# First expert's gate and up weights split ahead of the expert phase, in buffers shared with the output projection

## What was changed

The high and low buffers of the output projection move out of its phase and are shared with the gate and up weights of the experts; the down weights get buffers of their own. When the last product of the output projection is done, ScalarE writes the high halves of the first expert's eight gate and up slices into them, behind its work for the last tile. GpSimd makes the low halves of slices 0 to 3, behind its last pair of zero stores; the second pair of one-hot rows of the last tile is made by VectorE instead. The first expert's loads are no longer queued behind the tile loop but one at a time within it, from tile 4 on. In the expert phase the first expert's high halves and the low halves of slices 0 to 3 are counted as done at once, VectorE makes the other low halves (two gate pieces and two up pieces), and `rows_and_weights` moves from behind the first block to ahead of the first block's `x_low`. For the experts after the first nothing changes but the buffers' names.

```diff
@@ -1285,7 +1285,7 @@
 
 
 def project_out_and_route(nc, sem, K, x, norm_ffn, w_group, b_group, w_expert, b_expert, w_gu, w_down,
-                          w_stage, S, R):
+                          w_stage, w_hi, w_lo, S, R):
 
 
     x_v = x.rearrange("b (t p) d -> (b t) p d", p=P)
@@ -1298,8 +1298,6 @@
         def pb(name, shape):
             return ctx.enter_context(nc.psum_tensor(name, shape, F32))
 
-        w_hi = sb("wo_hi", [P, KC, D], F32R)
-        w_lo = sb("wo_lo", [P, KC, D], F32R)
         w_r = sb("w_router", [P, KC, NLG])
         b_r = sb("b_router", [P, NLG])
         nf = sb("norm_ffn_bc", [P, D])
@@ -1394,17 +1392,24 @@
                           allow_small_or_imprecise_dtypes=True).then_inc(made, 1)
                 pool.memset(zero[:, :], 0.0).then_inc(zero_made, 1)
                 pool.wait_ge(zero_made, 1)
-                with pool.Fori(0, NT) as tile:
-                    row = pool.snap((tile * 2 + NE) * P)
+
+                def clear(tile, row):
                     pool.wait_ge(y_turned, tile + 1)
                     for n in range(2):
                         pool.dma_start(S["ys"][bass.ds(row + n * P, P), :].rearrange("p (q d) -> p q d", q=4),
                                        zero[:, :].rearrange("p (o d) -> p o d", o=1).to_broadcast((P, 4, D // 4))
                                        ).then_inc(zeroed, 16)
+
+                with pool.Fori(0, NT - 1) as tile:
+                    clear(tile, pool.snap((tile * 2 + NE) * P))
                     pool.wait_ge(placed, tile + 1)
                     pool.tensor_tensor(tok1[:, :], tok[:, :], zero[:, 0:1], ALU.add)
                     pool.drain()
                     hots(pool, 1, tok1).then_inc(hot1_ready, 1)
+                clear(NT - 1, ((NT - 1) * 2 + NE) * P)
+                for k in range(KC // 2):
+                    pool.wait_ge(w_hid, KC + k + 1)
+                    pool.tensor_tensor(w_lo[:, k, :], w_stage[:, k, :], w_hi[:, k, :].bitcast(F32), ALU.subtract)
                 pool.wait_ge(zeroed, 32 * NT)
 
             @block.sync
@@ -1421,19 +1426,16 @@
                     sp.dma_start(nfT[:, :], norm_ffn.rearrange("l (c p) -> p (l c)", p=P)).then_inc(par, 16)
                     sp.dma_start(nf[:, :], norm_ffn.to_broadcast((P, D))).then_inc(par, 16)
 
-                def step(t, u):
-                    tile = sp.snap(t)
+                for t in range(2, NT):
+                    u, i = t % 2, t - 4
                     sp.wait_ge(y_turned, t - 1)
-                    sp.dma_start(y_in[u][:, :], S["y"][bass.ds(tile, 1)].rearrange("o p d -> (o p) d")).then_inc(y_sem[u], 16)
+                    sp.dma_start(y_in[u][:, :], S["y"][t]).then_inc(y_sem[u], 16)
                     sp.wait_ge(h1_ready, t - 1)
-                    sp.dma_start(x_in[u][:, :], x_v[bass.ds(tile, 1)].rearrange("o p d -> (o p) d")).then_inc(x_sem[u], 16)
-
-                with sp.Fori(1, NT // 2) as i:
-                    for u in range(2):
-                        step(2 * i + u, u)
-                sp.wait_ge(w_split, KC)
-                for i in range(KC + DE // P):
-                    load_expert_slice(sp, w_gu, w_down, slice(0, 1), i, w_stage).then_inc(w_next, 16)
+                    sp.dma_start(x_in[u][:, :], x_v[t]).then_inc(x_sem[u], 16)
+                    if i == 0:
+                        sp.wait_ge(w_split, KC)
+                    if i >= 0:
+                        load_expert_slice(sp, w_gu, w_down, slice(0, 1), i, w_stage).then_inc(w_next, 16)
                 sp.wait_ge(w_next, 16 * (KC + DE // P))
 
             @block.tensor
@@ -1561,6 +1563,10 @@
                         step(2 * i + u, u, True)
                 step(NT - 2, 0, False)
                 step(NT - 1, 1, False)
+                act.wait_ge(out_done, NT)
+                act.wait_ge(w_next, 16 * (KC + DE // P))
+                for k in range(KC):
+                    act.activation(w_hi[:, k, :], w_stage[:, k, :], ACT.Copy).then_inc(w_hid, 1)
                 act.wait_ge(d_ready, 2 * NT)
                 act.activation(R["gex"][:, :, :], gd[:, :, :], ACT.Exp)
                 act.activation(R["e2"][:, :], ed[:, :], ACT.Exp)
@@ -1682,6 +1688,8 @@
                                              op0=ALU.mult, op1=ALU.add).then_inc(placed, 1)
                     dve.drain()
                     hots(dve, 0, tok).then_inc(hot0_ready, 1)
+                    if isinstance(t, int) and t == NT - 1:
+                        hots(dve, 1, tok).then_inc(hot1_ready, 1)
 
                 def step(t, u, i, first, has_next):
                     residual(t, u, i)
@@ -1723,7 +1731,7 @@
                 dve.tensor_copy(R["slots"][:, :], ps_c[:, :])
 
 
-def experts(nc, sem, K, w_gu, w_down, w_stage, S, R, norm_final, h1, h1_in, nf):
+def experts(nc, sem, K, w_gu, w_down, w_stage, w_hi, w_lo, S, R, norm_final, h1, h1_in, nf):
 
 
 
@@ -1748,8 +1756,9 @@
         def pb(name, shape):
             return ctx.enter_context(nc.psum_tensor(name, shape, F32))
 
-        w_hi = sb("we_hi", [P, NPC, D], F32R)
-        w_lo = sb("we_lo", [P, NPC, D], F32R)
+        wd_hi = sb("wd_hi", [P, KD, D], F32R)
+        wd_lo = sb("wd_lo", [P, KD, D], F32R)
+        started = sb("ex_started", [P, 3])
         none = sb("idx_zero", [P, 1], I32)
         tok = sb("idx_tok", [P, 1], I32)
         xg = sb("xg", [P, D])
@@ -1779,6 +1788,11 @@
         gate_done, up_done, silu_ready, h_ready = sem("ex_gate"), sem("ex_up"), sem("ex_silu"), sem("ex_h")
         h_turned, h_hi, h_lo = sem("ex_h_turned"), sem("ex_h_hi"), sem("ex_h_lo")
         down_done, y_ready, y_out = sem("ex_down"), sem("ex_y"), sem("ex_y_out")
+
+        def split_of(w, wd, i):
+
+            k, c = PIECES[i]
+            return w[:, k, c] if k.start < KC else wd[:, k.start - KC:k.stop - KC, c]
 
         def counts(eng, e):
 
@@ -1898,8 +1912,8 @@
                             pe.wait_ge(h_lo, 2 * b + k // 2 + 1)
                         for h in range(2):
                             c = slice(h * 512, h * 512 + 512)
-                            last = mm3(pe, ps_y[:, c], hT_hi[:, k, :], hT_lo[:, k, :], w_hi[:, KC + k, c],
-                                       w_lo[:, KC + k, c], k == 0, k == KD - 1)
+                            last = mm3(pe, ps_y[:, c], hT_hi[:, k, :], hT_lo[:, k, :], wd_hi[:, k, c],
+                                       wd_lo[:, k, c], k == 0, k == KD - 1)
                     last.then_inc(down_done, 1)
 
                 turn_x(0)
@@ -1919,14 +1933,16 @@
                     if not isinstance(e, int):
                         for s in range(k.start, k.stop):
                             act.wait_ge(w_in_sem[s], 16 * e)
-                    act.activation(w_hi[:, k, c], w_stage[:, k, c], ACT.Copy).then_inc(w_hid, 1)
+                    act.activation(split_of(w_hi, wd_hi, i), w_stage[:, k, c], ACT.Copy).then_inc(w_hid, 1)
 
                 def top(e):
 
-                    for i in range(DP):
-                        w_high(e, i)
-                        if isinstance(e, int) and i == UP - 1:
-                            x_high(0)
+                    if isinstance(e, int):
+                        act.activation(started[:, 0:1], K["one"][:, :], ACT.Copy).then_inc(w_hid, DP)
+                        x_high(0)
+                    else:
+                        for i in range(DP):
+                            w_high(e, i)
                     first, n = counts(act, e)
                     if not isinstance(e, int):
                         act.wait_ge(down_done, first)
@@ -1984,15 +2000,31 @@
                 def w_low(e, i):
                     k, c = PIECES[i]
                     dve.wait_ge(w_hid, NP * e + i + 1)
-                    dve.tensor_tensor(w_lo[:, k, c], w_stage[:, k, c], w_hi[:, k, c].bitcast(F32), ALU.subtract).then_inc(w_split, 1)
+                    dve.tensor_tensor(split_of(w_lo, wd_lo, i), w_stage[:, k, c], split_of(w_hi, wd_hi, i).bitcast(F32),
+                                      ALU.subtract).then_inc(w_split, 1)
+
+                def low_done_before(c, n):
+
+                    dve.memset(started[:, c:c + 1], 1.0).then_inc(w_split, n)
 
                 def top(e):
-                    for i in range(UP):
-                        w_low(e, i)
                     if isinstance(e, int):
+                        half = KC // 2
+                        gate_done = sum(k.stop <= half for k, c in PIECES[:UP])
+                        up_done = sum(k.stop <= half for k, c in PIECES[UP:DP])
+                        low_done_before(1, gate_done)
+                        for i in range(gate_done, UP):
+                            w_low(e, i)
+                        low_done_before(2, up_done)
+                        for i in range(UP + up_done, DP):
+                            w_low(e, i)
+                        rows_and_weights()
                         x_low(0)
+                    else:
+                        for i in range(UP):
```

(17 more changed lines are left out.)

## What the kernel has to compute

```python
h = h + parallel_mixer(rmsnorm(h, norm_mix[l]), ...)          # ends in  y @ w_out
h = h + hier_moe(rmsnorm(h, norm_ffn[l]), ...)
return rmsnorm(h, norm_final)

def hier_moe(xn, w_group, b_group, w_expert, b_expert, w_gu, w_down):
    g_logit = (xt @ w_group).astype(f32) + b_group.astype(f32)      # 4 groups, the top one is taken
    e_logit = ((xt @ w_expert).astype(f32) + b_expert.astype(f32))  # 8 experts in it, the top two
    ...
    def expert_block(args):
        tok, wb, e = args
        xb = xt_pad[tok]
        gate, up = jnp.split(xb @ w_gu[e], 2, axis=-1)              # w_gu[e]: 1024 x 1024
        yb = (jax.nn.silu(gate) * up) @ w_down[e]                   # w_down[e]: 512 x 1024
        return yb.astype(f32) * wb[:, None]
    ys = lax.map(expert_block, ...)
    y = jax.ops.segment_sum(ys.reshape(-1, D), tok_buf, num_segments=T + 1)[:T]
```

## Where the time went without the edit

| what | value |
|---|---|
| median of 3 runs | 2109.12 us (2107.53 to 2110.85) |
| the profiled execution | 2112.11 us, span 2110.5 us |
| PE busy | 1910.1 us, 91% |
| VectorE busy | 1283.2 us, 61% |
| ScalarE busy | 1018.2 us, 48% |
| GpSimd busy | 230.8 us, 11% |

### Its profile

How to read it: one execution, slowest core, us unless ns; L and a number is a source line. 1 busy time by engine, 2 the same in 40 slices (tenths; PEclk the granted TensorE clock), 3 DMA queues, 4 the chain that set the end, 5 groups by cost and what they waited for, 6 DMA issues and landing times. The chain is left out here.

```text
span 2110.5 us, 33817 instructions
## 1 busy us (share of the span) xinstructions
PE 1910.1 (91%) x10406; PEld 1615.8 (77%) x10407; DVE 1283.2 (61%) x2488; ACT 1018.2 (48%) x1919; POOL 230.8 (11%) x256
## 2 busy tenths in 40 slices
PE   7999999996999799699997799999999999999940
PEld 6888888764788699588886677788888878888830
DVE  4410224577766488766776778566456865684658
ACT  4521333476533377611111677565455755574544
POOL 0000000000000011112223101001101110110034
PEclk9999999998999899899998899999999999999975
DMA  5332212243322499846666599957747995896699
GB/s 170 128 94 70 80 47 70 66 128 98 107 80 61 146 341 354 322 164 204 207 210 249 214 361 358 341 200 288 277 179 267 357 356 192 298 353 233 227 375 373
DMA packets 199232, 456.15 MB, mean 216 GB/s; under 512 B 29744, under 2 KB 87680, under 8 KB 199168
## 3 DMA queue, kind: packets, MB, share of 16 engines
q1 hardware_dynamic: 172240, 357.30, 48.0%
q0 software_dynamic: 15840, 57.68, 7.5%
q10 hardware_dynamic: 11088, 40.38, 4.8%
HBM read 341.31 MB, written 113.98 MB: 216 GB/s over the span
## 5 line engine op out<-in xcount | busy, mean ns | idle before, releaser
L1987 DVE TENSOR_TENSOR we_lo<-w_stage,we_hi 128x1024 fp32r<-128x1024 f32 (+1 forms) x416 | 451.0, 1137 | 55.5 <-ACT we_hi L1922 50.2
L1922 ACT ACTIVATE we_hi<-w_stage 128x1024 fp32r<-128x1024 f32 (+1 forms) x416 | 378.0, 993 | 56.7 <-DMA w_stage<-in_w_gu_dram 56.3
L68 PE MATMUL pe_u<-we_hi,xe_hi 128*128 128x256 f32 x720 | 204.0, 283 | 2.9 <-DVE we_lo L1987 2.9
L69 PE MATMUL pe_u<-we_lo,xe_hi 128*128 128x256 f32 x720 | 201.0, 279 | 0.0
L70 PE MATMUL pe_u<-we_hi,xe_lo 128*128 128x256 f32 x720 | 200.9, 279 | 0.0
L68 PE MATMUL pp<-xT_hi,wp_hi 128*128 128x512 f32 (+1 forms) x416 | 165.5, 398 | 15.2 <-DVE wp_lo L701 14.2
L2007 DVE TENSOR_TENSOR hh<-sg,pe_u 128x256 f32<-128x256 f32 x90 | 37.9, 421 | 217.2 <-PE pe_u L70 163.7
L69 PE MATMUL pp<-xT_lo,wp_hi 128*128 128x512 f32 (+1 forms) x416 | 164.2, 395 | 0.0
L70 PE MATMUL pp<-xT_hi,wp_lo 128*128 128x512 f32 (+1 forms) x416 | 164.0, 394 | 0.0
L68 PE MATMUL pe_g<-we_hi,xe_hi 128*128 128x512 f32 x360 | 145.0, 403 | 18.8 <-DVE we_lo L1987 16.1
L68 PE MATMUL pe_y<-we_hi,hT_hi 128*128 128x512 f32 x360 | 145.7, 405 | 0.0
(11 more groups left out here) (308 smaller groups left out, 4080.1 us busy)
## 6 DMA issues: line engine op xcount, KB each, us to landing
w_stage<-in_w_gu_dram SPq DMA_DIRECT2D x256, 512.0 KB, 8.6
w_stage<-in_w_down_dram SPq DMA_DIRECT2D x128, 512.0 KB, 11.9
s_ys<-ysb ACTq DMA_DIRECT2D x45, 512.0 KB, 7.9
s_ys<-zero_y POOLq DMA_DIRECT2D x32, 512.0 KB, 5.3
wp_stage<-in_w_in_dram SPq DMA_DIRECT2D x56, 256.0 KB, 3.5
r_kr<-s_kR SPq DMA_DIRECT2D x16, 640.0 KB, 7.7
r_val<-s_val SPq DMA_DIRECT2D x16, 514.0 KB, 8.3
p_early<-in_x_dram SPq DMA_DIRECT2D x16, 512.0 KB, 3.8
```

The lines of the kernel that those rows point to most:

```text
L68: pe.matmul(out, ah, bh, start=first, stop=False)
L69: pe.matmul(out, ah, bl, start=False, stop=False)
L1922: act.activation(w_hi[:, k, c], w_stage[:, k, c], ACT.Copy).then_inc(w_hid, 1)
L1987: dve.tensor_tensor(w_lo[:, k, c], w_stage[:, k, c], w_hi[:, k, c].bitcast(F32), ALU.subtract).then_inc(w_split, 1)
```

## Expected

TensorE was taken as the busy engine overall, idling at the phase boundary for tokens. 2.6 us of its wait removed plus 0.4 us downstream, less about 1.2 us at the boundary, gave 1.8 us faster: 2107.3 us, range 2102.5 to 2111.5.

## Timing with the edit

Run time went up by 0.59%.

The changed kernel took 2120.52 us (median of 8 runs, 2117.17 to 2122.85) against 2107.20 us (8 runs) before. The ratio is 1.0059, 95% interval 1.0047 to 1.0072: 12.4 us slower (0.0059 x 2107.2; the medians differ by 13.3 us). The forecast was 1.8 us faster. The profiled execution has a span of 2119.3 us.

The account below looks back on a forecast made before the run.

Parts of the forecast that it names:

- early splitting does not start TensorE sooner: At the first expert product (1174.13 us), TensorE waits for the gathered tokens' low half, not weights; that part is off the path.
- the price of GpSimd's four low halves to VectorE: End of routing: VectorE's small operations are sometimes held while GpSimd works (128x32 took 0.60 us); 1 us added in all.
- the way to the other side: GpSimd and VectorE hold each other up, barrier 6 us later, loads slow the gather: 2114 us; slower by over 0.2%: 0.09.
- GpSimd's own time: End of routing: GpSimd's four low halves take 10.3 us from 1151.2 us, ending about 1161.5 us, level with the barrier.
- The gain of 3 us: After the first block: rows_and_weights moved into earlier idle time lets the second expert's low halves start up to 3.5 us earlier.
- TensorE's wait for the second expert's first weights: At the second expert's first piece: 2.6 us of TensorE's waiting removed by VectorE's earlier low halves.
- where the forecast had 0.4 us: Downstream of the second expert: third expert's loads wait for those splits, so the head start goes on, 0.4 us more.
- The loads beside the first gather: At the first gather: the next expert's loads now run beside it, counted at nothing to 1 us.
- 1.2 us for the boundary: Between routing and experts: total cost subtracted from the gain, less about 1.2 us.

## Review

### Why the prediction was wrong

- **That early splitting does not start TensorE sooner was right.** TensorE's first gate product waited 2.69 us for the low half of the gathered tokens before and after; the weights were never what it waited for. Splitting weights ahead of the barrier could gain nothing there.

- **The step that failed is the price of GpSimd's four low halves to VectorE.** It was set at 1 us, from one small VectorE operation that had taken 0.60 us, and a hold of 6 us was named only as the way to the other side. It cost VectorE a standstill through all four: one operation of 128x8, 0.23 us before, took 10.52 us, and the table of slots was ready 28.57 us after the last tile's residual instead of 19.44 us. This is the main cause of the slowdown. With these four subtractions (and VectorE's one-hot rows) alone added to the kernel before, it took 2109.97 us against 2099.74, 10.2 us more. With them alone taken out of the changed kernel and given to VectorE, the ratio to before fell from 1.0059 to 1.0027, about 6.8 us less, and the table was ready after 18.30 us. So the hold is 10.3 us in the trace (28.57 - 18.30), and 1.1 us of it was won back by a part of the change that the forecast did not price: VectorE made the last one-hot rows itself and the table no longer waited for GpSimd's (18.30 against 19.44 us).
  The Trainium skill, "SBUF — State Buffer", section "SBUF: two separate sides", calls the ports that VectorE and GpSimd share an exclusive lock, which whichever starts first keeps for its whole instruction, and counts a VectorE operation with two SBUF inputs against a GpSimd operation that reads SBUF among the conflicts. The trace agrees that the one behind blocks fully, but here it was blocked for four instructions of GpSimd and not for one, and its recorded start (1153.80 us) is ahead of that of GpSimd's first subtraction (1154.92 us), so the trace does not settle which of the two came first to the ports.

- **The forecast of GpSimd's own time was right.** Four low halves were to take 10.3 us by doubling a 128x512 operation of 1.286 us; they took 9.37 us. The mistake was to ask only when GpSimd would end, level with the barrier, and not where VectorE would be meanwhile: in the chain of small operations that routes the last tile, with nothing else to do. The work was laid beside the one chain that sets the barrier.

- **The placement of the buffers was not in the sum at all, and cost 5.0 us.** The kernel before, with only the new buffers, took 2106.02 us against 2100.99 (ratio 1.0025, interval 1.0015 to 1.0035). The 128x256 up matmuls took 280 ns instead of 277 in the mean, and a block of 128 tokens 18.41 us instead of 18.20. The 5.1 us that the changed kernel still lost with all low halves on VectorE are of the same size, and its blocks took 18.41 us too. Which address does it was not found. With the new 12-byte tile allocated last, blocks 9 to 23 came back to 18.19 us, but the time of that kernel (2110.13 us, ratio 1.0033 to 1.0073) does not settle what the tile is worth.

- **The gain of 3 us had about the right size, but most of it was put on the wrong wait; that the size came out is luck.** 2.6 us were to come from TensorE's wait for the second expert's first weights, read as a wait for VectorE. In the kernel before, VectorE's low half did end that wait, but only its last 0.9 us (0.2 us in two like traces): TensorE's own loading of two numbers at the entry of the expert lasted until 1196.24 us, and the product began at 1197.19 us. With `rows_and_weights`, the preparation for the last phase, alone moved ahead of the first block's tokens, the low half was done 4.7 us early and TensorE still entered 3.51 us after the start of the last product ahead of it, instead of 2.96 us; in the changed kernel it was 2.55 us. The gain came one expert later, where the forecast had 0.4 us: from the second silu to the third the changed kernel took 18.39 us instead of 21.42 us, and 18.36 us with the move alone. From the first silu to the third the changed kernel took 39.26 us instead of 42.75 us. With the move alone little was left of it (2098.53 us against 2099.74, ratio 0.9990 with an interval that reaches 1.0001); in its trace TensorE's clock fell to 0.50 for 3.4 us at the second expert, where the gate products took 7.00 us instead of 5.80 us.

- **The loads beside the first gather were priced at 0 to 1 us and cost more there.** From issue to TensorE's transpose the gather took 7.05 us with them, 4.50 us when they were held back until the first tokens were turned, and 4.80 us before the change. The kernel with the loads held took 2111.99 us, ratio 1.0052, the same as the changed kernel within the intervals. In its trace the 3.00 us won up to the first silu are lost at the second expert: TensorE entered it 1.35 us later, and its gate products took 1.52 us longer, with the clock at 0.50. Whether that comes with the held loads or was chance is open.

The sum as forecast had 1.2 us for the boundary, and its parts (1 us of hold, 0 to 1 us for the loads, 0.4 us between 1161.1 and 1161.5 us) give no such figure. The sum as measured: 9.1 us at the end of routing (28.57 - 19.44), 5.0 us of buffers, 3.7 us up to the first silu (25.50 - 21.78), less 3.5 us up to the third (42.75 - 39.26), makes 14.3 us against a measured 12.4 us. The 3.7 us are 2.2 us of the gather, 1.0 us of GpSimd's small operation ahead of it, held behind VectorE's first low half, and 0.5 us from TensorE's first gate product to the silu.

### What to carry to other kernels

Before giving GpSimd elementwise work with two tensor inputs in SBUF, look at what VectorE does in that time. If it is a chain that something waits for, reckon with the whole length of GpSimd's work added to the chain, as here, and not with a fraction. Read how long a small VectorE instruction lasts beside a GpSimd one; a 128x8 operation of 10.52 us is the sign. Where a profile gives a wait to one engine, look up when that engine's piece was done and what the waiting engine's own queue did meanwhile: of 2.6 us only 0.9 us were to be had here. After a change of buffers, compare the time of one block in a stretch that was not touched, because a shift of 0.2 us a block went with 5 us here, and was not visible in any wait.

### What the runs showed of the hardware that was not expected

- A VectorE operation with two SBUF inputs, recorded as begun 1.1 us before GpSimd's first of four 128x1024 subtractions, ended only with the fourth: 10.52 us beside 9.37 us of GpSimd in one kernel, 8.72 us beside 7.58 us in another. It began during GpSimd's issue of two DMAs (from 1153.54 us, two of them in 1.50 us). That issue alone does not hold it: in the kernel before, the same operation began 0.27 us behind the same issue (1149.96 and 1149.69 us) and took 0.23 us.
- The other way round it was one instruction: GpSimd's 128x1 addition, begun 0.11 us behind a VectorE low half, took 1.17 us beside one of 128x1024 (1.22 us) and 0.63 us beside one of 128x512 (0.69 us), where 0.19 us is usual. It ended 0.05 to 0.06 us behind the first of several low halves in a row.
- Beside GpSimd's one-hot rows, with a single tensor input, small VectorE operations lost less than 0.5 us (0.60 us where 0.19 us is usual). In 13 tiles of the kernel before, a 128x1024 VectorE operation with two SBUF inputs ran wholly beside such a row of 2.07 us and took 1.27 to 1.28 us each time, as in the other tiles.
- The subtraction took 2.34 us on GpSimd with two different tensors and 1.90 us with the same tensor twice (9.37 and 7.58 us for four).
- The same 48 up matmuls in the same order took 5.33 or 5.54 us with the old buffers and 5.51 to 5.58 us with the new ones. No run here shows why, nor what chooses between the two levels within one execution.
- Where TensorE enters the second expert it stood for 2.6 to 3.9 us (start of the last down matmul to start of the first gate matmul) in all eight traces, whether the weights were ready early or not; from the third expert on it was 0.23 us. From the first of the two loads of its queue to the product it took 1.7 us in the five kernels where the weights were ready. What puts off these loads at the first entry is open.
- Three of the eight traces have TensorE's granted clock at 0.50 for 3.4 us, beginning 0.8 to 1.4 us after that entry. TensorE had stood idle for 3.51, 3.12 and 2.21 us before it there, and for 2.16 to 2.56 us in the five traces without the fall.
